# Multiplying expert outputs by the gate row on their way out of PSUM, and finishing the last norm by row halves

**Trace summary.** How to read it: one execution, slowest core, us unless ns; L and a number is a source line. 1 busy time by engine, 2 the same in 40 slices (tenths; PEclk the granted TensorE clock), 3 DMA queues, 4 the chain that set the end, 5 groups by cost and what they waited for, 6 DMA issues and landing times.

```text
span 1559.4 us, 19654 instructions
## 1 busy us (share of the span) xinstructions
PE 1370.4 (88%) x8150; PEld 1114.9 (71%) x8150; DVE 1149.8 (74%) x937; ACT 912.5 (59%) x773; POOL 57.4 (4%) x98
## 2 busy tenths in 40 slices
PE   4587468899994559999999999999999999999991
PEld 2374253599994447888888888888888888888870
DVE  8879701554443519888888888888888888888883
ACT  5583142543431417677677677677767767767761
POOL 0014101100000010000000000000000000000001
PEclk9899789999997759999999999999999999999996
DMA  9968989995551248999999999999999999999962
GB/s 369 169 176 283 243 246 385 385 424 222 200 192 45 84 167 340 376 365 402 373 373 397 379 361 401 378 375 395 374 368 398 377 374 396 374 374 386 376 251 96
DMA packets 96658, 493.13 MB, mean 316 GB/s; under 512 B 20097, under 2 KB 31617, under 8 KB 43057
## 3 DMA queue, kind: packets, MB, share of 16 engines
q1 hardware_dynamic: 74320, 451.35, 76.1%
q10 hardware_dynamic: 15056, 18.35, 4.5%
q0 software_dynamic: 7184, 22.08, 3.7%
HBM read 471.85 MB, written 19.90 MB: 315 GB/s over the span
## 4 chain that ended last, share of the span: by engine, by line
PE 82%; DVE 6%; DMA 4%; ACT 3%; issue 2%; ACTq 2%; POOL 1%; SPq 0%; DVEq 0%; POOLq 0%
PE bank L1171 13%; PE bank L1175 13%; PE bank L1172 13%; PE bank L1198 6%; PE bank L1199 6%; PE bank L1203 6%; PE bank L1079 3%; PE bank L1080 3%; PE bank L1084 3%; ACT s_mem L489 2%; PE bank L1183 2%; PE bank L1048 1%; PE bank L1106 1%; PE bank L1107 1%; PE bank L1112 1%
## 5 line engine op out<-in xcount | busy, mean ns | idle before, releaser
L1438 DVE TENSOR_TENSOR w_lo<-weight_ring,w_hi 128x2048 fp32r<-128x2048 f32 x369 | 824.2, 2287 | 76.6 <-ACT w_hi L703 76.1
L703 ACT ACTIVATE w_hi<-weight_ring 128x2048 fp32r<-128x2048 f32 x369 | 685.7, 1915 | 56.6 <-PE bank L1203 55.7
L1171 PE MATMUL bank<-w_hi,x_hi 128*128 128x512 f32 x896 | 355.4, 397 | 1.4 <-DVE x_lo L1588 1.4
L1172 PE MATMUL bank<-w_hi,x_lo 128*128 128x512 f32 x896 | 350.1, 391 | 0.0
L1175 PE MATMUL bank<-w_lo,x_hi 128*128 128x512 f32 x896 | 240.3, 390 | 1.2 <-DVE w_lo L1438 1.2
L1175 PEld LDWEIGHTS bank<-w_lo,x_hi 128*128 128x128 f32 x896 | 168.6, 188 | 37.0 <-DVE w_lo L1438 1.7
L1171 PEld LDWEIGHTS bank<-w_hi,x_hi 128*128 128x128 f32 x896 | 168.8, 188 | 35.7 <-DVE x_lo L1588 1.8
L1172 PEld LDWEIGHTS bank<-w_hi,x_lo 128*128 128x128 f32 x896 | 169.0, 189 | 33.6
L1198 PE MATMUL bank<-w_hi,h_hi 128*128 128x512 f32 x448 | 175.1, 391 | 1.4 <-DVE h_lo L1583 1.4
L1199 PE MATMUL bank<-w_hi,h_lo 128*128 128x512 f32 x448 | 174.4, 389 | 0.0
L815 ACT ACTIVATE late_mem<-bank 128x512 f32<-128x512 f32 x56 | 33.5, 599 | 189.0 <-PE bank L1175 189.0
(11 more groups left out here) (251 smaller groups left out, 1163.4 us busy)
## 6 DMA issues: line engine op xcount, KB each, us to landing
weight_ring<-e_gate SPq DMA_DIRECT2D x112, 1024.0 KB, 7.2
weight_ring<-e_up SPq DMA_DIRECT2D x112, 1024.0 KB, 8.0
weight_ring<-e_down SPq DMA_DIRECT2D x112, 1024.0 KB, 7.0
s_mem<-ada_w SPq DMA_DIRECT2D x48, 1024.0 KB, 10.6
weight_ring<-w_gate SPq DMA_DIRECT2D x11, 1024.0 KB, 9.2
weight_ring<-w_up SPq DMA_DIRECT2D x11, 1024.0 KB, 9.3
weight_ring<-w_down SPq DMA_DIRECT2D x11, 1024.0 KB, 4.9
expert_rows<-late_mem POOLq DMA_DIRECT2D x1, 8192.0 KB, 66.2
```

The source lines that it names most:

```text
L703: nc.scalar.activation(w_hi[:, u % NPIECE], ring[:, u % NSLOT], ACT.Copy).then_inc(S("high"), 1)
L1171: mm(dst, x_hi[:, 4 * half + k, 0:P], wh[:, k], start=half == 0 and k == 0, stop=False)
L1172: mm(dst, x_lo[:, 4 * half + k, 0:P], wh[:, k], start=False, stop=False)
L1438: tt(w_lo[:, u % NPIECE], ring[:, u % NSLOT], w_hi[:, u % NPIECE].bitcast(F32), SUB).then_inc(S("low"), 1)
```

**Starting point.**

| what | value |
|---|---|
| median of 3 runs | 1559.41 us (1558.23 to 1564.81) |
| the profiled execution's own time | 1561.03 us |
| its span | 1559.4 us |
| busy: TensorE, VectorE, ScalarE | 1370.4 us (88%), 1149.8 us (74%), 912.5 us (59%) |
| one chunk late in the stream (1383.00 to 1400.00 us, a stretch of 17.00 us) | TensorE busy 17.00 us, VectorE 14.74 us, ScalarE 11.88 us |
| TensorE's waits from 580 to 1515 us | one, of 1.2 us, for `w_lo` |
| last down products end, last `y_out` begins | about 1525.1 us |
| the four gathers are issued at | 1531.60, 1532.91, 1534.19 and 1535.44 us |
| the last scaling of rows ends | 1556.2 us |

**Reference program.**

```python
logits = h.astype(jnp.float32) @ router
top_vals, top_idx = lax.top_k(logits, TOP_K)
weights = jax.nn.softmax(top_vals, axis=-1)
combine = jnp.sum(jax.nn.one_hot(top_idx, N_EXPERTS) * weights[..., None], axis=-2)
out = jnp.zeros_like(h)
for e in range(N_EXPERTS):
    out = out + combine[..., e:e + 1] * swiglu(h, w_gate[e], w_up[e], w_down[e])
...
h_lat = h_lat + g_f * out
return rms_norm(h_lat, norm_final)
```

**Change tried.**

`y_out` goes from ScalarE's program to VectorE's and multiplies by the gate row as it reads PSUM. The gate row is then no factor of the final sums, which become one fused multiply and add per gathered quarter. The gathers run half by half (first and second row of tokens 0 to 127, then of the others), each with a semaphore of its own. Mean square, root, reciprocal and scaling are done for each half. ScalarE takes a root of a value that nobody reads, ahead of the squares.

```diff
-            for c, dst in enumerate((first, second)):
-                for t in range(TT):
+            for t in range(TT):
+                for c, dst in enumerate((first, second)):
                     nc.gpsimd.indirect_dma_start(dst[:, t], None, token_rows,
-                                                 bass.IndirectOffsetOnAxis(place[:, 2 * c + t:2 * c + t + 1], 0)).then_inc(S(f"y_rows{c}"), 16)
+                                                 bass.IndirectOffsetOnAxis(place[:, 2 * c + t:2 * c + t + 1], 0)).then_inc(S(f"y_rows{c}{t}"), 16)
@@ ScalarE
-                def y_out(le):
-                    used("down", NF1 * (le + 1) - 1)
-                    if not (j is None and le == 0):
-                        act.wait_ge(S("Y_stored"), expert_no(j, le) * 16)
-                    for h in range(2):
-                        nc.scalar.activation(Ysb[:, h * 512:(h + 1) * 512], bank[4 + h][:, :], ACT.Copy).then_inc(S("Y_out"), 1)
...
-                    if c == 1 and le:
-                        y_out(le - 1)
...
-                y_out(experts(j) - 1)
...
+            nc.scalar.activation(small[:, 50:51], small[:, 16:17], ACT.Sqrt)
             squares(hlat, u_tok, small[:, 32:34], "sq4", "h4")
-            act.wait_ge(S("ms4"), 1)
-            nc.scalar.activation(small[:, 32:34], small[:, 32:34], ACT.Sqrt).then_inc(S("rt4"), 1)
+            for t in range(TT):
+                act.wait_ge(S("ms4"), t + 1)
+                nc.scalar.activation(small[:, 32 + t:33 + t], small[:, 32 + t:33 + t], ACT.Sqrt).then_inc(S("rt4"), 1)
@@ VectorE
+                def y_out(le):
+                    dve.wait_ge(S("piece_used"), unit(j, "down", NF1 * (le + 1) - 1, 1)[1] + 1)
+                    if not (j is None and le == 0):
+                        dve.wait_ge(S("Y_stored"), expert_no(j, le) * 16)
+                    for h in range(2):
+                        cols = slice(h * 512, h * 512 + 512)
+                        tt(Ysb[:, cols], bank[4 + h][:, :], bd[:, 5, cols], MUL).then_inc(S("Y_out"), 1)
...
                     lows("gate", g)
                     lows("up", g)
+                    if c == 1 and le:
+                        y_out(le - 1)
                     if g:
                         h_low(g - 1)
                         lows("down", g - 1)
...
                 h_low(NF1 * experts(j) - 1)
+                y_out(experts(j) - 1)
...
-            link(V.memset(small[:, 40:41], 0.0))
             fq, sq = quarters(first), quarters(second)
-            dve.wait_ge(S("y_rows0"), 32)
-            for j in range(4):
-                link(stt(fq[:, j], fq[:, j], small[:, 30 + j // 2:31 + j // 2], half(bd[:, 5], j), MUL, MUL))
-            dve.wait_ge(S("y_rows1"), 32)
-            for j in range(4):
-                link(tt(hq[:, j], hq[:, j], fq[:, j], ADD))
-                link(stt(sq[:, j], sq[:, j], small[:, 34 + j // 2:35 + j // 2], half(bd[:, 5], j), MUL, MUL))
-                link(tt(hq[:, j], hq[:, j], sq[:, j], ADD))
-                if j % 2:
-                    dve.sem_inc(S("h4"), 1)
-            inverse_rms(small[:, 32:34], None, 2, 4)
             dve.wait_ge(S("rows_d"), 16)
             for t in range(TT):
-                stt(u_tok[:, t], hlat[:, t], small[:, 32 + t:33 + t], bd[:, 3], MUL, MUL).then_inc(S("result"), 1)
+                for c, (v, w) in enumerate(((fq, 30 + t), (sq, 34 + t))):
+                    dve.wait_ge(S(f"y_rows{c}{t}"), 16)
+                    stt(hq[:, 2 * t], v[:, 2 * t], small[:, w:w + 1], hq[:, 2 * t], MUL, ADD)
+                    link(stt(hq[:, 2 * t + 1], v[:, 2 * t + 1], small[:, w:w + 1], hq[:, 2 * t + 1], MUL, ADD))
+                dve.sem_inc(S("h4"), 1)
+            for t in range(TT):
+                col = small[:, 32 + t:33 + t]
+                dve.wait_ge(S("sq4"), t + 1)
+                ts(col, col, 1.0 / D, EPS, MUL, ADD).then_inc(S("ms4"), 1)
+                dve.wait_ge(S("rt4"), t + 1)
+                link(V.reciprocal(col, col))
+                stt(u_tok[:, t], hlat[:, t], col, bd[:, 3], MUL, MUL).then_inc(S("result"), 1)
```

**After the run.** About level: a run takes 0.48% less time than it did.

The changed kernel takes 1554.07 us (median of 20 runs, 1545.46 to 1562.51) against 1562.00 us for the kernel before in as many runs (1556.89 to 1566.44). The ratio estimated from all these runs is 0.9952, with a 95% interval of 0.9939 to 0.9965: about 7.5 us faster, with 5.5 to 9.5 us inside the interval. (The two medians by themselves lie 7.9 us apart.) The profiled execution has a span of 1552.3 us.

What follows compares the result with a forecast made beforehand. TensorE was taken to bind the stream, with the tail a serial chain. A 7.7 us gain (7.1 us sums, 1.3 us table, minus 0.65 us small steps) gave 1551.7 us, range 1549.2 to 1555.8 us.

Steps and rivals of the forecast that it cites:

- The stream keeps its length: Seven expert boundaries: two VectorE multiplies, about 1.4 us, fall into a 1.11 us wait; about 0.3 us pushed into idle time.
- The rival: Strongest way to slower: seven boundaries pass VectorE's 1.4 us to TensorE, costing 9.8 us, giving 1561.5 us; no separate chance given.
- The sums: Tail: eight fused operations of 0.77 us replace sixteen passes, start 1.1 us earlier, end near 1543.7 us; gain 7.1 us.
- the step that foresaw no wait: Tail sums: gathers land near 1537.4, 1538.7, 1540.0 and 1541.2 us, so VectorE finds each later half landed.
- The table load: Tail, before the root: the 1.28 us load goes, done by the spare root during the last products; gain 1.3 us.
- the halved root step: Tail end: half 1 adds a second round of small steps, a loss of 0.65 us.
- the line of 0.5%: Whole kernel, 1551.6 us: faster by over 0.5% had 0.48, within 0.5% 0.48, slower by over 0.5% 0.04.

**Why the prediction was right, and where its steps were off.**

**Main cause.** The kernel is about 7.5 us faster (ratio 0.9952) because the serial tail behind the last expert is 8.25 us shorter in the traces, and most of that comes from the fused sums. The tail is counted here from the start of the last `y_out`, the pass that takes the last expert's products out of PSUM, to the end of the last scaling. With the gate row multiplied in that pass, a gathered quarter needs one fused multiply and add in place of a multiply and an add. With this fusion alone, and gathers, root step and table load as before, the tail fell from 31.09 us to 24.64 us: 6.45 us of the 8.25 us. With everything but the fusion it was 28.02 us, a gain of 3.07 us, and the kernel took 0.9975 of the time before (0.9958 to 0.9992).

**The stream keeps its length: right.** The forecast was that two multiplies of about 0.7 us at each of seven boundaries between experts fall into VectorE's wait, with about 0.3 us pushed on. The first gate product to the last took 938.1 us before and after. At the last boundary the multiplies took 1.28 us in all, since the second starts before the first has ended, and even the next operation of VectorE was not late. The rival, that all seven boundaries pass their 1.4 us on to TensorE (1561.5 us), did not occur.

**The sums: close in total, three sizes off.** The forecast let the first gather land 5.6 us after its issue, as the second had before, and the others 1.3 us apart like their issues, so that no fused pass waits. In the trace the first pass began 4.40 us after the first issue, and 11.09 us after the start of `y_out` where 12.3 us was forecast. But the second and third gather came 2.3 and 1.9 us behind the one before, and VectorE waited 0.92 and 0.48 us: the step that foresaw no wait failed. The eight passes without waits, as the kernel with the fusion alone shows them, took 5.87 us where 6.2 us was forecast. That errors of opposite sign nearly cancel is luck: the sums ended 18.2 us after the start of `y_out`, and 18.6 us was forecast.

**The table load and the halved root step: right in sign, but not two separate terms.** The forecast entered 1.3 us gained by the load and 0.65 us lost by a second round of small steps. Each depends on the other, measured from the end of the sums to the end of the last scaling. Taking the spare root away from the changed kernel put the 1.28 us load back on the chain and cost 1.44 us (6.09 against 4.65 us); the rest is that the first root no longer starts under the readout of the square. With one root step for both halves the load's absence was worth 1.07 us (5.46 us before, 4.39 us in the changed kernel with one root step), because before the mean square had run under the load. Halving the root step cost 0.26 us without the load (4.65 against 4.39 us), since mean square and root of the first half run partly under ScalarE's last square, and 0.63 us with it (6.09 against 5.46 us). So the 0.65 us was the price of halving next to a load that the same change removes. Together the two gave 0.81 us where 0.65 us was forecast. The halves bring nothing here, because the first half's root is queued behind the second half's square.

The Trainium skill, in "ScalarE activation tables: per-element evaluation and per-set limits", section "What a function is on this engine", puts two functions of different sets one table load of 1283 ns apart. The rows here agree, with 1.28 us for the load.

**The time.** The forecast gain was 7.7 us; 7.5 us was measured in the timed runs and 8.25 us in the tails of the two traces. The forecast time, 1551.7 us, was 2.4 us low because it started from 1559.41 us, a median of three; in 20 runs the kernel before took 1562.00 us and the changed one 1554.07 us, inside the range of 1549.2 to 1555.8 us. The ratio is within a hair of the line of 0.5%, where the chances were split evenly, and its interval covers the line, so the runs do not decide on which side of it the kernel lies.

**What to carry to other kernels.**

A factor that is the same for every row belongs in the pass that has to read PSUM anyway, ahead of a gather or a weighted sum: 16 passes on the critical tail became eight, for 0.2 us more in the copy. Look for the place of an added operation by the idle time ahead of its successor on that engine, not by the engine's busy share; here VectorE, 87% busy late in the stream, took two passes of 0.68 us at each of seven boundaries without lengthening the stream. Splitting the root step by halves did not pay, because the engine's own queue did not let the first half pass. A small step that had run under a longer one comes onto the chain when the longer one goes: the mean square did so here when the table load went. And gains of parts measured one by one may add up to more than the whole.

**What the runs showed of the hardware that was not expected.**

Gathers issued 1.3 us apart don't land 1.3 us apart. The moves behind the last products in the changed kernel, as the view of transfers from 1526 to 1560 us lists them:

```profile
DMA  0000950000579988883000000078680000000000
GB/s 0 19 10 5 414 207 0 0 0 0 72 284 347 308 337 347 260 357 145 10 0 0 0 0 0 0 289 328 265 352 0 0 0 0 0 0 0 0 0 0
out<-late_mem ACTq DMA_DIRECT2D x2, 512.0 KB, 2.6
expert_rows<-late_mem POOLq DMA_DIRECT2D x1, 512.0 KB, 3.0
late_mem<-expert_rows,flag POOLq DMA_INDIRECT x4, 5.7
```

A column is 0.85 us, and the four gathers fill seven columns at 260 to 357 GB/s, with a slower one on either side. 2 MB in some 6.5 us is an average of about 1.6 us for each, longer than the 1.3 us between issues, so a later gather has more of the earlier ones still under way. That the late landings come from this is an argument and not shown: the rate alone would add 0.3 us for each further gather. The first was used 4.4 us after its issue, the second and third 5.4 and 6.0 us, 1.0 and 0.6 us more each. VectorE did not wait for the fourth, so it landed before 1543.16 us; the median of 5.7 us over the four, the middle of 5.4 and 6.0 us, puts it at about 6 us or more as well. The kernel before could show only the second landing (5.55 us), since VectorE waited there for two gathers together, and this is how 5.6 us came to be taken for all four.
